# Seams between main experts: four small moves in a one-core trunk kernel

## The edit

It does five things. (1) ScalarE makes the high part of a round's block 6 (the third block that the round's first step uses) at the end of the seam, between block 59 and the evacuation of the ups, and no longer inside the round; before the first round it stands ahead of the side expert's row evacuations. (2) For that, ScalarE's loop over the two halves of a round is written out twice in the program. (3) TensorE loads the next expert's row class at the head of the seam, not behind the wait for the gathered rows' low part. (4) TensorE clears the two banks and turns the one-hot matrix ahead of the turn of the ups, not behind it. (5) In the last round the low part of the side expert's second tile is made in two halves; the second half moves behind the last plain step, and TensorE waits for it before the second scatter of the side expert.

```diff
@@ scalar, mixed_steps
                     hidden_hi(s + k + 1, kind)
-                    hi(b + 2, six)
+                    if k or w:
+                        hi(b + 2, six)
@@ scalar
             def main_round(i, kind):
-                with act.Fori(0, 2) as w:
+                for w in range(2):
                     mixed_steps(i, w, kind)
@@ scalar, next_main
                 gates(s, B_MAIN + 56 + 6 * six, kind)
                 hi(B_MAIN + 59, six)
+                hi(B_MAIN + 6, six + ROUND)
                 ups_folded(s, B_MAIN + 58 + 6 * six, kind)
@@ scalar, before the first round
                                  ACT.Copy).then_inc(side_ohT_done, 1)
+            hi(B_MAIN + 6)
             act.wait_ge(side_gather_ps, 1)
@@ vector, side_y_lo
                 dve.wait_ge(side_yh_done, 1)
-                nc.vector.tensor_tensor(yl[:, 1, :], acc[:, :], yh[:, 1, :].bitcast(f32), ALU.subtract).then_inc(side_yl_done, 1)
+                side_sum_lo(0)
+
+            def side_sum_lo(n):
+                cols = slice(n * BANK, (n + 1) * BANK)
+                nc.vector.tensor_tensor(yl[:, 1, cols], acc[:, cols], yh[:, 1, cols].bitcast(f32),
+                                        ALU.subtract).then_inc(side_yl_done, 1)
@@ vector, last_round
                 plain_step(s + 6, kind, six + 2, True)
+                side_sum_lo(1)
@@ tensor, next_main
                 six, s, e = ROUND * i, S_MAIN + STEPS * (i + 1), i + SOLO + 1
+                next_need = need_of(pe, e)
                 pe.wait_ge(silu_done, silus(s))
...
                 pe.wait_ge(xel_done, 2 * e + 2)
-                next_need = need_of(pe, e)
                 main_gates(B_MAIN + 54, next_need, six)
...
                 main_ups(B_MAIN + 54, s, next_need, six)
-                main_turn(s, next_need)
                 pe.wait_ge(res_done, 2 * e + 8)
                 clear(DOWN[0])
                 pe.wait_ge(onehot_done, e + 1)
                 onehot_turn(1, bank[3]).then_inc(ohT_ps, 1)
+                main_turn(s, next_need)
@@ tensor, after the last step
             main_rows(B_MAIN + 47, 2, True, need, six)
+            pe.wait_ge(side_yl_done, 2)
             scatter(SIDE, 2, SCAT_SIDE, side_onehotT, (1,))
```

## The computation

```python
FF_DIM = 7 * D_MODEL // 2      # 3584
N_EXPERTS, TOP_K = 8, 2

def swiglu(h, w_gu, w_down):
    gu = h @ w_gu
    return (jax.nn.silu(gu[..., :FF_DIM]) * gu[..., FF_DIM:]) @ w_down

def moe_swiglu(h, w_router, w_gu, w_down):
    logits = (h @ w_router).astype(jnp.float32)
    top_vals, top_idx = lax.top_k(logits, TOP_K)
    gates = jax.nn.softmax(top_vals, axis=-1)
    comb = jnp.sum(jax.nn.one_hot(top_idx, N_EXPERTS) * gates[..., None], axis=-2)
    y = jnp.zeros_like(h)
    for e in range(N_EXPERTS):
        y = y + comb[..., e:e + 1] * swiglu(h, w_gu[e], w_down[e])
    return y
```

## Where the time went without the edit

| | before |
|---|---|
| time, median of 3 | 1530.06 us |
| profiled execution, its own time | 1529.99 us |
| its span | 1528.2 us |
| PE busy | 1482.6 us (97%) |
| DVE busy | 1248.7 us (82%) |
| ACT busy | 1028.4 us (67%) |
| one high part (ACT, 128x2048) | 1919 ns |
| one low part (DVE, 128x2048) | 2288 ns |

### One profiled run, no edit

The page is one execution under the profiler, slowest core; times in us unless marked ns, Lnnn a source line. Parts: engine busy times, 40 slices in busy tenths (PEclk is TensorE's granted clock), DMA queues, the critical chain, the costliest instruction groups (busy, mean ns, idle before and its releaser), DMA issues.

```text
span 1528.2 us, 21865 instructions
## 1 busy us (share of the span) xinstructions
PE 1482.6 (97%) x7133; PEld 1220.4 (80%) x7134; DVE 1248.7 (82%) x1091; ACT 1028.4 (67%) x1005; POOL 208.6 (14%) x143
## 2 busy tenths in 40 slices
PE   8999999999999989999999999999999999999997
PEld 7888788888879977777887887788788878887875
DVE  6843758454458979999888889999999999999998
ACT  5344453444446758986776777788788878788885
POOL 0000000000000005897104002000230032000000
PEclk9999999999999999999999999999999999999999
DMA  9753455646535159999999999999999999999994
GB/s 342 259 193 135 138 189 178 211 168 212 190 119 194 35 186 332 394 370 379 394 396 330 390 369 332 381 379 390 362 393 383 393 356 396 384 392 351 390 377 176
DMA packets 197649, 456.13 MB, mean 298 GB/s; under 512 B 9066, under 2 KB 17722, under 8 KB 197564
## 3 DMA queue, kind: packets, MB, share of 16 engines
q1 hardware_dynamic: 193340, 444.84, 79.9%
q0 software_dynamic: 1728, 5.27, 1.0%
q10 hardware_dynamic: 2496, 4.86, 0.9%
HBM read 452.84 MB, written 2.11 MB: 298 GB/s over the span
## 4 chain that ended last, share of the span: by engine, by line
PE 83%; DVE 9%; issue 4%; DMA 2%; ACT 2%; DVEq 0%; SPq 0%; POOL 0%; POOLq 0%; ACTq 0%
PE bank L2275 18%; PE bank L2267 11%; PE bank L2268 11%; PE bank L2265 7%; PE bank L2386 6%; DVE wlo L1368 5%; PE bank L2374 4%; PE bank L2295 3%; PE bank L2296 3%; PE bank L2303 3%; PE bank L2376 2%; PE bank L2377 2%; PE bank L2687 2%; ACT whi L742 1%; PE bank L2655 1%
## 5 line engine op out<-in xcount | busy, mean ns | idle before, releaser
L1368 DVE TENSOR_TENSOR wlo<-raw,whi 128x2048 fp32r<-128x2048 f32 x410 | 925.8, 2288 | 156.1 <-ACT whi L742 152.1
L742 ACT ACTIVATE whi<-raw 128x2048 fp32r<-128x2048 f32 x410 | 774.7, 1919 | 287.2 <-PE bank L2268 161.8
L2275 PE MATMUL bank<-wlo,xx 128*128 128x512 f32 x1200 | 318.4, 394 | 12.5 <-DVE wlo L1368 11.2
L2275 PEld LDWEIGHTS bank<-wlo,xx 128*128 128x128 f32 x1200 | 222.2, 188 | 73.6 <-DVE wlo L1368 28.8
L2267 PE MATMUL bank<-whi,xx 128*128 128x512 f32 x640 | 251.3, 393 | 2.4 <-ACT whi L742 1.8
L2268 PE MATMUL bank<-whi,xx 128*128 128x512 f32 x640 | 249.2, 389 | 0.0
L2265 PE MATMUL bank<-whi,xx 128*128 128x512 f32 x560 | 156.0, 400 | 3.8 <-DVE xx L1839 3.2
L2267 PEld LDWEIGHTS bank<-whi,xx 128*128 128x128 f32 x640 | 120.2, 188 | 28.0 <-issue 1.9
L2268 PEld LDWEIGHTS bank<-whi,xx 128*128 128x128 f32 x640 | 120.2, 188 | 24.4
L2265 PEld LDWEIGHTS bank<-whi,xx 128*128 128x128 f32 x560 | 103.0, 188 | 30.3 <-issue 10.1
L2386 PE MATMUL bank<-wlo,hT 128*128 128x512 f32 x392 | 105.8, 392 | 0.1
(11 more groups left out here) (372 smaller groups left out, 1892.3 us busy)
## 6 DMA issues: line engine op xcount, KB each, us to landing
raw<-in_moe_w_gu SPq DMA_DIRECT2D x216, 1024.0 KB, 7.8
raw<-in_moe_w_down SPq DMA_DIRECT2D x108, 1024.0 KB, 8.6
raw<-in_ffn_w_gu SPq DMA_DIRECT2D x28, 1024.0 KB, 5.2
raw<-in_ret_w_in SPq DMA_DIRECT2D x24, 1024.0 KB, 6.6
raw<-in_ffn_w_down SPq DMA_DIRECT2D x14, 1024.0 KB, 5.0
raw<-in_ret_w_out SPq DMA_DIRECT2D x8, 1024.0 KB, 4.9
raw<-in_conv_w_pw SPq DMA_DIRECT2D x16, 512.0 KB, 4.4
spare<-in_moe_w_gu SPq DMA_DIRECT2D x8, 1024.0 KB, 8.0
```

Of the source, the lines that this page charges most:

```text
L742: nc.scalar.activation(whi[base % SPLIT][:, :], ring[place][:, :], ACT.Copy).then_inc(hi_done, 1)
L1368: nc.vector.tensor_tensor(wlo[base % SPLIT][:, :], ring[home(base, six)][:, :], whi[base % SPLIT][:, :].bitcast(f32), ALU.subtract).then_i ...
L2275: last = nc.tensor.matmul(dst[:, :], both, wl, start=False, stop=kc == DC - 1)
```

## Timing with the edit

New time over old: 1.0098, so slower.

| | before | after |
|---|---|---|
| time, median (runs) | 1530.11 us (4) | 1546.08 us (4), 1544.91 to 1547.87 |
| ratio, 95% interval | | 1.0098 (1.0085 to 1.011) |
| span of the profiled execution | 1528.2 us | 1546.0 us |

What follows compares the result with a forecast made beforehand. The prediction took TensorE (busy 97%) to bound the program, but VectorE the seams. Its terms, 2.2 - 0.3 + 0.6 = 2.5 us saved, gave 1527.5 us, 0.17% less, with a range of 1525.8 to 1529.4 us.

Steps and rivals of the forecast that it cites:

- saves a jump and is off the path: ScalarE's loop over a round's two halves written out twice: one jump fewer, no effect on the time credited.
- The sum: Whole kernel: 2.2 us gained at round starts, 0.3 lost at seams, 0.6 gained in the last round; 2.5 us in all.
- making early the high part of block 6: First round and three seams: VectorE no longer waits at a round's first step, TensorE's stop shrinks; 2.2 us gained.
- the new copy: At the seams: 1.9 us of copy may delay the ups' evacuation, turn and VectorE's product; 0.1 us a seam, 0.3 lost.
- loading the row class early: Seam head: takes the register load out of TensorE's 0.97 us stop before the first gates; no gain of its own credited.
- the order of clearing and turn: At the seams: clearing and one-hot turn moved ahead fill TensorE's time during the copy's delays; no separate gain given.
- TensorE did soon meet the same low parts: After a seam's first gates: TensorE, started earlier, soon waits for the same low parts, so the earlier start earns nothing itself.
- The half low part: Last round: half of VectorE's 1.21 us ahead of TensorE's 2.73 us stop moves to where VectorE idles; 0.6 us gained.
- The strongest way to the other side: At three seams: the copy delays turn and product some 0.7 us more each, VectorE's gain lost; about 1531.5 us.

## Afterwards

### Why the prediction was wrong

**The main cause.** ScalarE's program of one pass over a main round grew so long, when its loop over two half rounds was written out for both of the paths it can take, that parts of it were loaded again at every pass: with the loop written out and nothing else changed the kernel took 1553.64 us against 1530.56. At each of the three seams of the changed kernel ScalarE stood about 5 us (5.52 at the first, where it had stood 1.76 us before) behind the jump over the path not taken, and at two of them about 3.6 us (1.2 before) behind the jump back to the loop's head. The proof is a kernel that executes exactly the instructions of the old one and differs only in program that these inputs never enter: with that path's half rounds written out it took 1555.09 us against 1530.56. And the changed kernel with that unused path cut took 1527.82 us against 1530.50. Counted in the built programs, ScalarE's loop over the rounds has 287 instructions before, 501 after the change and 383 with only the unused path written out; the loops of 301 and 308 in the two fast kernels that kept all the moves ran without stops. For this program the limit lies between 308 and 383 if it is the loop's length that counts; it may be the reach of each jump, which grew with it.

The section "Instruction fetch mechanics" of the page "Runtime: NRT & Kernel Launch" of the Trainium skill says that a taken branch to a target outside the window held makes the engine wait until the target's page is fetched. The trace agrees: one instruction queue moved 44 packets instead of 30, and five of them start inside ScalarE's stops, 1.6 to 1.9 us before it starts again. The same section says that this is one reason why kernels prefer full unrolling where possible. Here only an inner loop of two was unrolled, inside a loop that stayed, and that cost 23 us (1553.64 against 1530.56): for such a part the measurement decides against it.

**The step that failed.** The prediction said of the loop written out that it "saves a jump and is off the path", and so put its cost at nothing; alone it cost 23 us. ScalarE was indeed not the bound, 67% busy, but it stands at the head of a chain: it makes the rounded high part of each weight block, VectorE subtracts that for the low part, and at a seam, where one expert ends and the next begins, VectorE also waits for it before the low part of the gathered rows, on which the next expert's first products (the gates) depend. A stop of 5 us is longer than the slack of that chain. TensorE's stop at the first gates rose from 1.05, 0.97 and 0.96 us at the three seams to 4.06, 3.44 and 3.35.

**The stop was paid twice.** After those stops TensorE's granted clock fell to half for part of the next 6.7 us (means of 0.64, 0.55 and 0.75 in the three stretches, where the kernel before kept 1.00). Over the three seams the stretch up to the first gates grew by 7.9 us (17.02 to 24.87), that behind them by 6.7 us (25.83 to 32.51), the rest by 1.8: in all 16.3 us. The middle one holds no added work and no longer wait; four matmuls there took 2.07 us instead of 1.18.

**The forecast gain was real, but credited to the wrong move.** With the loop kept and all moves made, the kernel took 1528.09 us, 2.5 us less than before. The sum had forecast 2.5, but that the two agree is luck, for its terms were wrong. It took 2.2 us from making early the high part of block 6 (the third block of a round's first step), charged 0.3 us for the new copy, and gave nothing to loading the row class early or to the order of clearing and turn. Without ScalarE's moves the kernel still took 1.8 us less (1528.76, with an interval that just reaches no gain), and its three seams were as short: 69.44 us against 69.42 with them and 70.81 before. Two moves on TensorE's side had gone uncredited. The row class loaded at the head of a seam cut the stop at the first gates from 0.97 to 0.31 us (the clearing and the turn come only behind these gates); TensorE did soon meet the same low parts, as the prediction said, and of the 2.08 us saved at three seams 1.20 were lost again in the stretch behind. The turn of the one-hot matrix ahead of the turn of the ups let ScalarE copy it 0.28 us after ScalarE was free instead of 1.2, so that the high part of block 6 came early by itself. Which of the two carries how much was not separated. The early high part helps for certain only before the first round, where the stretch from the one-hot turn to the low part of block 6 shrank from 10.44 to 10.08 us with it and stayed at 10.44 without.

**The half low part**, by which half of a subtraction on VectorE leaves the place ahead of a stop in the last round, was sized rightly: TensorE's stop there fell from 2.73 to 2.20 us, 0.53 us against the 0.6 forecast.

**The strongest way to the other side** was looked for in the wrong place: it priced the new copy's place ahead of the ups' evacuation, some 0.7 us a seam, and came to about 1531.5 us (its own terms add up to 1531.9). The copy's place cost nothing to be seen once the loop was kept: 69.42 us of seams with it, 69.44 without. The real fault was that the range held no price at all for more program: one changed line doubled a loop's body in both paths.

### What to carry to other kernels

Count a loop's program, with the paths it never takes, before writing an inner loop out: here a loop of up to 308 instructions ran its jumps without a stop to be seen, and loops of 383 and more stood 3.5 to 5.5 us at far jumps, on an engine whose busy share says nothing of it. The signs were a grown packet count of an instruction queue (44 and 41 for 30) and idle time right behind a jump that the profile puts down to "issue" or to something long done. And where two moves both bring the same event forward, price each with the other already made, or the gain is credited to the wrong one.

### What was not expected of the hardware

Program that is never executed cost 24.5 us (1555.09 against 1530.56), with the stops at the jump over it and at the jump back to the head of the loop that holds it. In the changed kernel such a stop of ScalarE came out at TensorE as a stop of 3.35 to 4.06 us followed by half clock. Shorter stops did this now and then: in the kernel with all moves and the loop kept, TensorE in the profiled execution fell to half clock after the stop of 2.20 us in the last round (two groups of four matmuls took 1.91 and 1.86 us), in the one without ScalarE's moves it did not after 2.19 us (1.08 and 1.20 us). That kind of chance, about a microsecond, is as large as the difference between these two kernels.
